# PEER retrieval inside a decoder layer: 112 candidate sums for 256, bf16 one-hots of places without POOL, two top-16 lists by turns, other steps for fronts, backs and gate groups

**Profiler page.** How to read it: one execution, slowest core, us unless ns; L and a number is a source line. 1 busy time by engine, 2 the same in 40 slices (tenths; PEclk the granted TensorE clock), 3 DMA queues, 4 the chain that set the end, 5 groups by cost and what they waited for, 6 DMA issues and landing times.

```text
span 3779.2 us, 69048 instructions; the slowest of 8 cores (3751.0 to 3779.2 us)
## 1 busy us (share of the span) xinstructions
PE 2871.2 (76%) x21476; PEld 1939.3 (51%) x21476; DVE 2252.4 (60%) x5603; ACT 1723.9 (46%) x2440; POOL 584.1 (15%) x759
## 2 busy tenths in 40 slices
PE   3696686673123977798888888888888888889996
PEld 1354565562012644565655565565556556556663
DVE  5343543442858756757866884785687588544222
ACT  1344531111067255555636645663663665476221
POOL 5332014331212200101110110111011011000000
PEclk9898857886555988999999999999999999999997
DMA  7997856875643854676776677687667758668884
GB/s 128 166 141 137 175 122 146 184 185 129 134 89 83 278 178 148 206 246 199 264 241 224 212 255 236 204 259 234 226 213 256 238 190 278 219 226 273 284 293 147
DMA packets 215152, 760.20 MB, mean 201 GB/s; under 512 B 24576, under 2 KB 38784, under 8 KB 212752
## 3 DMA queue, kind: packets, MB, share of 16 engines
q1 hardware_dynamic: 203024, 674.33, 55.1%
q0 software_dynamic: 11776, 81.44, 15.1%
HBM read 799.03 MB, written 105.12 MB: 239 GB/s over the span
## 4 chain that ended last, share of the span: by engine, by line
PE 34%; DVE 21%; issue 9%; ACT 9%; DMA 2%; DVEq 1%; POOL 1%; ACTq 0%; SPq 0%; POOLq 0%
PE ps_y L1481 14%; PE ps_h L1459 13%; DVE av L1265 3%; PE ps_g L1469 2%; ACT ohB L1366 2%; DVE scr L1164 2%; DVE ohA L1271 2%; PE ps_x L1397 2%; ACT G L1353 2%; DVE i L1163 2%; DMA h1f<-h1d 2%; ACT gl L1347 1%; PE ps_x L1437 1%; DVE v L1166 1%; DVE i L1168 1%
## 5 line engine op out<-in xcount | busy, mean ns | idle before, releaser
L1481 PE MATMUL ps_y<-Vt,av 128*128 128x512 bf16 x4096 | 1019.4, 394 | 50.3 <-DVE h L1258 49.5
L1459 PE MATMUL ps_h<-xn2T,Ut 128*128 128x256 bf16 x8192 | 996.7, 276 | 1.0 <-ACT gl L1347 0.4
L1459 PEld LDWEIGHTS ps_h<-xn2T,Ut 128*128 128x128 bf16 x8192 | 812.5, 99 | 222.4 <-issue 20.8
L1265 DVE TENSOR_TENSOR av<-gl,G 128x512 bf16<-128x512 f32 x512 | 405.7, 796 | 724.8 <-ACT gl L1347 717.0
L1347 ACT ACTIVATE gl<-ps_h 128x512 f32<-128x512 f32 x512 | 304.0, 594 | 811.0 <-PE ps_h L1459 799.7
L1481 PEld LDWEIGHTS ps_y<-Vt,av 128*128 128x128 bf16 x4096 | 397.6, 101 | 464.1 <-issue 106.2
L1469 PE MATMUL ps_g<-ohB,ohA 128*128 128x128 bf16 x2048 | 212.9, 231 | 373.8 <-ACT G L1353 364.8
L1353 ACT ACTIVATE G<-ps_g 128x512 bf16<-128x512 f32 x512 | 317.7, 620 | 110.6 <-PE ps_g L1469 109.3
L1469 PEld LDWEIGHTS ps_g<-ohB,ohA 128*128 128x128 bf16 x2048 | 152.5, 102 | 417.7 <-issue 410.1
L1365 ACT ACTIVATE gex<-idxT 128x1024 bf16<-128x1024 bf16 x256 | 269.5, 1053 | 187.8 <-DVE ohA L1274 187.3
L1117 POOL TENSOR_TENSOR oh<-oh,i16f 128x512 f32<-128x512 f32 x128 | 199.7, 1579 | 753.0 <-DVE oh L1207 753.0
(11 more groups left out here) (190 smaller groups left out, 3166.7 us busy)
## 6 DMA issues: line engine op xcount, KB each, us to landing
Ut<-euvb SPq DMA_DIRECT2D x512, 512.0 KB, 5.0
Vt<-euvb SPq DMA_DIRECT2D x512, 512.0 KB, 4.7
euvb<-euv POOLq DMA_DIRECT2D x64, 1024.0 KB, 13.9
Wq<-wqb SPq DMA_DIRECT2D x64, 512.0 KB, 6.1
xt<-xh SPq DMA_DIRECT2D x32, 512.0 KB, 15.4
od<-o_sb SPq DMA_DIRECT2D x48, 260.0 KB, 4.9
o<-od SPq DMA_DIRECT2D x16, 780.0 KB, 10.7
xr<-xh SPq DMA_DIRECT2D x16, 512.0 KB, 11.0
```

Source lines behind the costliest of these rows:

```text
L1265: dve.tensor_tensor(out=av[n % 4][:].rearrange("p e (g t) -> p e g t", t=4), in0=gl[n % 3][:].rearrange("p e (g t) -> p e g t", t=4), in1= ...
L1459: mm = pe.matmul(ps_h[n % 2][:, e, :], lhsT=Ut[n % NU][:, e, c, :], rhs=xn2T[b % 3][:, c, :], start=(c == 0), stop=(c == 7))
L1481: mm = pe.matmul(ps_y[tt][:, hf * 512:(hf + 1) * 512], lhsT=av[m % 4][:, e, tt * 128:(tt + 1) * 128], rhs=Vt[m % NU][:, e, hf * 512:(hf + ...
```

**Starting point.**

| what | value |
|---|---|
| median of 3 runs | 3793.8 us (3791.58 to 3799.91) |
| the profiled execution | 3780.78 us, its span 3779.2 us on the slowest core |
| PE busy, share of the span | 2871.2 us, 76% |
| DVE busy | 2252.4 us, 60% |
| ACT busy | 1723.9 us, 46% |
| POOL busy | 584.1 us, 15% |
| 940 to 980 us (first front): PE, DVE, ACT busy | 9.03, 34.22, 1.20 us |
| 1180 to 1220 us (before step 0): PE, DVE, ACT busy | 12.62, 35.70, 33.06 us |
| 2700 to 3000 us (in the loop): PE, DVE, ACT busy | 257.80, 216.22, 166.75 us |
| 3300 to 3600 us (in the loop, last fronts done): PE, DVE, ACT busy | 278.83, 116.78, 156.91 us |
| ps_h matmuls, first and last start | 1228.9 and 3722.4 us |

**Computes.**

```python
q = (xt @ w_q).reshape(N, PEER_HEADS, 2, D_KEY // 2)
s = jnp.einsum('nhpc,pkc->nhpk', q, sub_keys, preferred_element_type=jnp.float32)
s_half, i_half = lax.top_k(s, PEER_TOPK)
cand = (s_half[:, :, 0, :, None] + s_half[:, :, 1, None, :]).reshape(
    N, PEER_HEADS, PEER_TOPK * PEER_TOPK)
top_s, top_c = lax.top_k(cand, PEER_TOPK)
i1 = jnp.take_along_axis(i_half[:, :, 0], top_c // PEER_TOPK, axis=-1)
i2 = jnp.take_along_axis(i_half[:, :, 1], top_c % PEER_TOPK, axis=-1)
expert = (i1 * N_KEYS + i2)
gate = jax.nn.softmax(top_s, axis=-1)
h = jnp.einsum('td,tkd->tk', xb, expert_u[eb], preferred_element_type=jnp.float32)
act = (jax.nn.gelu(h, approximate=False) * gb).astype(xb.dtype)
y = jnp.einsum('tk,tkd->td', act, expert_v[eb])
```

**Patch.** The sums of pairs are made for 112 of the 256 places: the first 4 of one half with all 16 of the other, and the other 12 with the first 4. POOL makes them in two operations. top16_pair runs two lists by turns, one operation of each at a time, in place of one list after the other. The place of a chosen sum is decoded by two shifts and a maximum on DVE and five small operations on POOL; ACT copies the places out to 1024 bf16 elements (tabx); DVE compares with iota, multiplies by the key numbers and sums, in bf16, once for both halves. Fronts start at other steps (front_base 26, 86, 146, 206, 266, 326 for blocks 2 to 7, where it was 17, 81, 145, 209, 273, 337), the backs' steps keep clear of the fronts' use of ps_x, and the groups' steps follow the fronts. In a step the first group and its store now stand ahead of the ps_h matmuls and of the gelu; a second group stays behind them. The semaphores follow.

```diff
--- before.py
+++ after.py
...
@@ -950,14 +951,34 @@
         NBLK, NSTEP, LEAD = 8, 512, 32
+        FRONT_BASE = [-200, -34]
+        for B in range(2, NBLK):
+            FRONT_BASE.append(max(64 * (B - 2) + 4, FRONT_BASE[-1] + 60))
         def front_base(B):
-            return 64 * (B - 2) + 17 if B > 1 else (-200, -34)[B]
+            return FRONT_BASE[B]
         def back_base(b):
             return 64 * (b + 1)
         def chunk_step(j):
-            return 8 + 6 * j
+            return 6 + 6 * j
+        FRONT_BANK = {front_base(B) + p for B in range(1, NBLK) for p in [3, 5, 59] + [chunk_step(j) for j in range(8)]}
+        def back_steps(b):
+            out = []
+            n = back_base(b) + 4
+            for k in range(12):
+                n += 2
+                while any(m in FRONT_BANK for m in (n - 1, n, n + 1)):
+                    n += 1
+                out.append(n)
+            return out[:6], out[6:]
+        BACK = [back_steps(b) for b in range(NBLK)]
         def group_step(gi):
@@ -965,7 +986,8 @@
             b, g = divmod(gi, 64)
             if b == 0:
                 return g // 2 - LEAD
-            return 64 * (b - 1) + max(29 + 35 * g // 64 if b == 1 else 17 + 47 * g // 64, g + 2)
+            first = front_base(b) + 64 - 64 * (b - 1)
+            return 64 * (b - 1) + max(first + (64 - first) * g // 64, g + 2)
         groups = {}
...
                         yield front_base(B) + chunk_step(j) + 3
-                        pool.wait_ge(s_top, top_at(q) + 20)
-                        pool.tensor_tensor(out=cand[:], in0=bc(v16[q % 2][:, :, 0, :].unsqueeze(3), [128, 2, 16, 16]),
-                                           in1=bc(v16[q % 2][:, :, 1, :].unsqueeze(2), [128, 2, 16, 16]), op=ALU.add).then_inc(s_cand, 1)
+                        v = v16[q % 2]
+                        pool.wait_ge(s_half, 20 * (q + 1))
+                        if q >= 2:
+                            pool.wait_ge(s_e, 3 * (q - 2) + 2)
+                        pool.tensor_copy(out=i16b[q % 2][:], in_=i16[q % 2][:]).then_inc(s_i16b, 1)
+                        if q:
+                            pool.wait_ge(s_ct, 13 * q)
+                        pool.tensor_tensor(out=cand[:, :, 0:64].rearrange("p t (a b) -> p t a b", b=16), in0=bc(v[:, :, 0, 0:4].unsqueeze(3), [128, 2, 4, 16]),
+                                           in1=bc(v[:, :, 1, :].unsqueeze(2), [128, 2, 4, 16]), op=ALU.add).then_inc(s_cand, 1)
+                        pool.tensor_tensor(out=cand[:, :, 64:112].rearrange("p t (a b) -> p t a b", b=4), in0=bc(v[:, :, 0, 4:16].unsqueeze(3), [128, 2, 12, 4]),
+                                           in1=bc(v[:, :, 1, 0:4].unsqueeze(2), [128, 2, 12, 4]), op=ALU.add).then_inc(s_cand, 1)
                         yield front_base(B) + chunk_step(j) + 5
-                        for half in range(2):
-                            pool.wait_ge(s_top, cand_at(q) + 14 + half)
-                            pool.tensor_tensor(out=oh[half][:], in0=oh[half][:], in1=bc(i16f[:, :, half, :].unsqueeze(2), [128, 2, 16, 16]),
-                                               op=ALU.mult).then_inc(s_sel, 1)
+                        pool.wait_ge(s_ct, 13 * (q + 1))
+                        if q:
+                            pool.wait_ge(s_tabx, q)
+                        pool.tensor_copy(out=dec[0][:], in_=tc[:]).then_inc(s_ab, 1)
+                        pool.tensor_scalar(out=dec[1][:], in0=ab[:, :, 0, :], scalar1=4.0, scalar2=12.0, op0=ALU.min, op1=ALU.mult).then_inc(s_ab, 1)
+                        pool.tensor_scalar(out=dec[2][:], in0=ab[:, :, 0, :], scalar1=4.0, scalar2=None, op0=ALU.mult).then_inc(s_ab, 1)
+                        pool.wait_ge(s_ab, 5 * q + 2)
+                        pool.tensor_tensor(out=dec[0][:], in0=dec[0][:], in1=dec[1][:], op=ALU.subtract).then_inc(s_ab, 1)
+                        pool.wait_ge(s_ab, 5 * q + 4)
+                        pool.tensor_tensor(out=ab[:, :, 1, :], in0=dec[0][:], in1=dec[2][:], op=ALU.subtract).then_inc(s_ab, 1)
                 def back(b):
                     yield back_base(b) + 5
...
+                def top16_pair(src, vout, iout, s, at, brk):
+                    n = src[0].shape[-1]
+                    for i in range(2):
+                        dve.max(out=vout[i][:, 0:8], in_=src[i]).then_inc(s, 1)
+                    for i in range(2):
+                        dve.wait_ge(s, at + 1 + i)
+                        dve.max_index(out=iout[i][:, 0:8], in_max=vout[i][:, 0:8], in_values=src[i]).then_inc(s, 1)
+                    for i in range(2):
+                        dve.match_replace(out=scr[i][:, 0:n], in_to_replace=vout[i][:, 0:8], in_values=src[i], imm_value=-1e30).then_inc(s, 1)
+                    if brk is not None:
+                        yield brk
+                    for i in range(2):
+                        dve.wait_ge(s, at + 5 + i)
+                        dve.max(out=vout[i][:, 8:16], in_=scr[i][:, 0:n]).then_inc(s, 1)
+                    for i in range(2):
+                        dve.wait_ge(s, at + 7 + i)
+                        dve.max_index(out=iout[i][:, 8:16], in_max=vout[i][:, 8:16], in_values=scr[i][:, 0:n]).then_inc(s, 1)
...
-                                if tt == 0:
-                                    dve.wait_ge(s_sch, q + 1)
-                                for half in range(2):
-                                    top16(sch[q % 2][:, tt, half, :], scr[half][:, 0:128], v16[q % 2][:, tt, half, :], i16[q % 2][:, tt, half, :],
-                                          top_at(q) + 10 * tt + 5 * half)
+                            v, ix, sc = v16[q % 2], i16[q % 2], sch[q % 2]
+                            yield base + 1
+                            dve.wait_ge(s_sch, q + 1)
+                            if q >= 2:
+                                dve.wait_ge(s_i16b, q - 1)
+                                dve.wait_ge(s_cand, 2 * (q - 1))
+                            yield from top16_pair([sc[:, 0, i, :] for i in range(2)], [v[:, 0, i, :] for i in range(2)], [ix[:, 0, i, :] for i in range(2)],
+                                                  s_half, 20 * q, None)
+                            yield base + 2
+                            yield from top16_pair([sc[:, 1, i, :] for i in range(2)], [v[:, 1, i, :] for i in range(2)], [ix[:, 1, i, :] for i in range(2)],
+                                                  s_half, 20 * q + 10, base + 3)
                         if j:
-                            yield front_base(B) + chunk_step(j) + (2 if j < 8 else 0)
-                            dve.wait_ge(s_sel, 2 * q)
+                            r = q - 1
+                            yield base + 3
+                            dve.wait_ge(s_tabx, r + 1)
+                            dve.tensor_tensor(out=oh[:], in0=tabx[:], in1=bc(iota[:, 0:16].unsqueeze(1).unsqueeze(1), [128, 4, 16, 16]), op=ALU.is_equal).then_inc(s_e, 1)
+                            yield base + 4
+                            dve.wait_ge(s_e, 3 * r + 1)
+                            dve.wait_ge(s_i16b, r + 1)
+                            dve.tensor_tensor(out=oh[:], in0=oh[:], in1=bc(i16b[r % 2][:].rearrange("p t s a -> p (t s) a").unsqueeze(2), [128, 4, 16, 16]),
+                                              op=ALU.mult).then_inc(s_e, 1)
                             if j == 1 and B:
                                 dve.wait_ge(s_it, B)
+                            dve.wait_ge(s_e, 3 * r + 2)
                             with nc.allow_low_precision(reason="a sum with one term up to 127, exact in bf16"):
-                                for half in range(2):
-                                    dve.reduce_sum(out=isel[half][:, :, j - 1, :], in_=oh[half][:], axis=AX.X).then_inc(s_top, 1)
+                                dve.reduce_sum(out=isel[:].rearrange("p t s h k -> p (t s) h k")[:, :, j - 1, :], in_=oh[:], axis=AX.X).then_inc(s_e, 1)
                         if j < 8:
-                            yield front_base(B) + chunk_step(j) + 4
-                            dve.wait_ge(s_cand, q + 1)
-                            at = cand_at(q)
-                            for tt in range(2):
-                                top16(cand[:, tt, :, :].rearrange("p a b -> p (a b)"), scr[tt][:], ts[:, tt, j, :], tc[:, tt, :], at + 5 * tt)
-                            yield front_base(B) + chunk_step(j) + 5
-                            dve.wait_ge(s_top, at + 10)
-                            dve.tensor_single_scalar(out=tab[:, 0, :, :], in_=tc[:], scalar=4, op=ALU.logical_shift_right).then_inc(s_top, 1)
-                            dve.tensor_single_scalar(out=tab[:, 1, :, :], in_=tc[:], scalar=15, op=ALU.bitwise_and).then_inc(s_top, 1)
-                            dve.tensor_copy(out=i16f[:], in_=i16[q % 2][:]).then_inc(s_top, 1)
-                            for half in range(2):
-                                dve.wait_ge(s_top, at + 11 + half)
```

(119 more changed lines are left out.)

32 lines of the change are left out of this document (6 added, 26 removed).

**Outcome.** Faster: a run takes 4.3% less time than it did.

| what | before | with the change |
|---|---|---|
| time of undisturbed runs | 3791.6 to 3799.9 us, median 3793.6 | 3630.3 and 3635.3 us |
| ratio, 95% interval | 1 | 0.9573 (0.955 to 0.9596) |
| the profiled execution, its span | 3780.78 us, 3779.2 us | 3635.25 us, 3633.7 us |
| first front's start to the first ps_h matmul, median of 8 cores | 315.1 us | 298.1 us |
| the loop, first to last ps_h matmul, median of 8 cores | 2493.6 us | 2352.1 us |

The kernel is 4.3% faster.

What follows compares the result with a forecast made beforehand. The prediction took PE to set the pace in the step loop, its largest wait being for ACT's eviction of ps_g. Sum: 3794 - 165 (group order) - 15 (first front) + 8 (ACT's copies), about 3620 us, range 3560 to 3720.

Steps and rivals of the forecast that it cites:

- the order of the groups: Step loop: first group and eviction ahead of the ps_h matmuls take two thirds, 165 us, off PE's 253.5 us wait.
- the lighter work of DVE: DVE's work per head shrinks through shorter lists, bf16 one-hots and one sum; 15 us in the first front.
- in the loop that is off PE's path: Step loop: DVE's and POOL's savings per head lie off PE's path, so the sum has no loop term for them.
- the length of the lists alone: DVE, each head: ten list operations fall from 428 ns to 295 ns each, about 1.4 us less.
- the first front: DVE busy some 34 of 40 us there: eight heads give 15 us; ACT takes back about 8 before step 0.
- ACT's new copies: ACT: 64 copies of 1024 elements, about 1.05 us each, 67 us; room in the loop, about 8 us before step 0.
- The way to a slower kernel that was named: Loop: ACT stands at the new copy, PE loses 3 us for each of 56 heads, about 3950 us; slower 0.04.
- the number of steps with two groups: Step loop: steps that make two groups hardly change, 131 to 126 by the formulas of the step.

**Why the prediction was right in its time and wrong in its cause.**

The prediction said 3620 us, 3560 to 3720; the kernel took 3630 to 3635 us (ratio 0.9573, 0.955 to 0.9596). The number came out close by luck, because two errors cancelled: the order of the groups was priced at 165 us and gave 32 to 60 of the step loop, and the lighter work of DVE was priced at nothing there, while the rest of the change gave 81 to 110.

**The main cause is the time that DVE spends in its queue on the top-16 lists.** With DVE's and POOL's work on the heads put back, and all else of the change kept but the steps inside a front that belong to this work, the kernel was at a ratio of 0.9927 to before (0.9894 to 0.9959), and the step loop 2468.6 us against 2352.1 with the change and 2493.6 before. The largest part is the two lists by turns: with that alone undone the kernel was at 0.986 (0.979 to 0.993) and the loop 89 us longer. The shorter lists are second: at 256 cells again 0.9724, the loop 57 us longer. These two parts come to 146 us, more than the 116.5 of all the work together, so they overlap; the part of the bf16 one-hots was not measured alone.

**Failed: "in the loop that is off PE's path".** The prediction gave the loop nothing for DVE's lighter work, since DVE was busy only 216 of 300 us and PE waited in the main for ACT. But DVE works through one queue in order, and lists of several us stand in it ahead of the one-hots that PE's groups need, the multiply that ps_y needs, and the products that free ACT's buffer. ACT, in order too, waited 186.7 us in the loop for DVE's ohA, up to 7.6 us at a time; then its gelu and its stores are late, and the profile puts PE's wait under ACT. Two runs that changed DVE's lists and left ACT's work as it was show it. With the lists one after the other again ACT waited 176.1 us for ohA where it is 132.6 with the change, and PE waited 208.8 us in the loop for ACT's store of G where it is 152.2; with lists of 256 again that wait was 192.9. The chain of waits gave the sign: DVE held 21% of it before, 10% after, 21% with DVE's and POOL's work put back, and 16% with the turns alone undone. A mean busy share of 72% hid it. The share says where to look and not how much there is to win: with the order put back it was 6% in a kernel whose loop was 60 us longer.

**Failed: the order of the groups as the main term, 165 us.** The gate group and its store ahead of the ps_h matmuls gave, alone on the kernel before, a ratio of 0.9942 (0.9889 to 0.9994) and 32 us of the loop. PE's wait for the store fell from 253.5 to 203.2 us; ACT's wait for DVE's ohA rose from 186.7 to 262.7 us, and PE's waits for DVE's one-hots and transposed rows took part of the gain back. With the whole change the wait stands at 152.2 us, and undoing the order alone costs 60 us of loop. The mechanism is there; its size was taken from the wait's total, without asking whether ACT and DVE could be on time for the earlier place. The parts do not add up: the rest of the change is worth 81 us of the loop without the order (2493.6 to 2412.4) and 110 with it (2461.7 to 2352.1).

**Missed: DVE's gaps and its overlap.** The prediction counted the length of the lists alone, 1.4 us per head. That size was right: with lists of 256 again the queue is 91 us longer over 64 heads. The two lists by turns were in the change and entered no term. By the traces the list operations took 801.4 us of DVE's queue before and 482.5 after (the time in which one of them ran, and the idle time ahead of them); with the turns undone 709.4, with 256 cells 573.1.

On this point a page of the Trainium skill would have led the same way. "VectorE: DVE Perf Modes", in "Rules for kernel authors", says of chained operations on this engine to keep their count low, and not the semaphores. In "The DRAIN you can't avoid" it reports eight copies that took the same time with a semaphore behind each as with one at the end. By that rule the kernel with the lists by turns and the one with the lists one after the other would spend the same time, as their operations, waits and semaphore updates are the same in number. This case's trace differs: DVE's queue is 227 us longer where each operation waits for the one just before it. The measurement decides.

**Missed in size: the first front.** Predicted were 15 us from DVE less 8 us to ACT, 7 us; measured 17 (315.1 to 298.1 us from the first front's start to the first ps_h matmul). The first front itself, up to ACT's copy of its transposed rows (idxT), took 149.2 us before and 116 after on the median core (on the slowest 909.98 to 1058.36 and 930.65 to 1045.66); so 33 us were won in it, over twice the 15, and about half was lost behind it. With the lists one after the other again the first front took 143.6 us, so most of the 33 us is the turns, which the prediction had left out. ACT of the changed kernel:

```profile
1045.66 0.81 ACT L1365 ACTIVATE idxT<-ps_x 128x768 bf16<-128x768 bf16 x1 [5.38 <-PE ps_x L1470]
...
1067.91 1.06 ACT L1344 ACTIVATE xn2b<-h1f 128x1024 bf16<-128x1024 f32 x1 [12.73 <-DMA h1f<-h1d]
```

The second front now waits for its tokens, a load that was issued at 1009.50 and landed 58 us later; the DMA engines were busy 0.96 of 1020 to 1060 us. Why the load took so long was not tried.

**Right: ACT's new copies.** 64 of them, 1.05 us each, 67.3 us. In the loop ACT waited 60.5 us at them for POOL's chain, up to 4.6 us at a time. The way to a slower kernel that was named, PE losing 3 us per head to this, did not come about.

**The steps.** The prediction took the number of steps with two groups as nearly the same, 131 and 126, and gave it no term. With the lower bound of a group's step, g + 2, which those two numbers leave out, the formulas give 117 and 112. The groups of the last three blocks, spread over more steps, are worth 18 us of loop: with them at step 17 again there are 133 such steps, and it took 2370.2 us.

**What to carry to other kernels.**

An engine that is busy 70% of the time and works in order can set the pace of one that is busy 86%: before its work is called off the path, look at its share of the chain of waits, and at what waits for it at second hand. Dependent short operations in one queue cost gaps that no busy time shows, and the overlap that independent ones would have; where two independent sequences exist, run them by turns. The total of a wait is not what its removal brings (here 32 us of loop came from a wait of 253.5); the part that comes depends on whether its partners can be early.

**What the runs showed of the hardware that was not expected.**

Between two operations of DVE of which the second waits for the first, 0.10 us pass (2509.54 to 2509.64), and operations that do not depend on each other overlap: two MAX8 of some 0.27 us in 0.45 us. A pair of lists of 112 took 3.48 us one after the other, and 2.32 by turns.

In the kernel before, DVE's multiply with two operands in SBUF took 1.76 us where it met POOL's f32 product of 512 elements, and 0.69 us where it did not:

```profile
2517.78 3.27 POOL L1117 TENSOR_TENSOR oh<-oh,i16f 128x512 f32<-128x512 f32 x2 [12.02 <-DVE oh L1207]
2518.16 1.76 DVE L1265 TENSOR_TENSOR av<-gl,G 128x512 bf16<-128x512 f32 x1
...
2521.22 0.69 DVE L1265 TENSOR_TENSOR av<-gl,G 128x512 bf16<-128x512 f32 x1 [1.30 <-ACT gl L1347]
```

Over the execution that is 796 against 693 ns in the mean, 51 us of DVE's busy time (405.7 to 354.8). The Trainium skill, "SBUF — State Buffer", in "Who interferes with whom", says that a VectorE instruction with two SBUF inputs contends with a GpSimd instruction that reads SBUF, and that the order of issue decides which of the two is blocked. The trace agrees with the first part; POOL's product had begun 0.38 us earlier here, but no run varied the order. With products of POOL added to the changed kernel the longest multiply took 1.64 us, the mean 707 ns, and the loop was 2.8 us longer: such meetings cost when they happen, and how often they do hangs on the steps.
